# Last 256 tokens of the down projection with tokens on partitions, residual and row sums included

## The edit

R3T goes from 432 to 448, so 128 tokens of each half are left. These are computed with tokens on partitions: for each half h and each chunk c of 512 features, one PSUM bank gets 12 matmuls with the f16 activations as weights (128 tokens) and 512 columns of w_down moving, and then four f32 matmuls that add the residual, with a 128x128 block of `xrow` as weights and an f32 identity moving. To have 512 features side by side the eight w_down groups are put in SBUF in pairs at other places, and groups 2 and 3 change order (`dgrp`). The row sums come from `accum_out` of a ScalarE square over 512 features, and VectorE adds the four. The output is one VectorE operation per chunk from PSUM, (x * r) * g, with the gain `gB` broadcast to all partitions by a DMA, stored 512 features at a time. `fin0` of the rows is spread among the chunks.

```diff
-R3T = 432
+R3T = 448
...
-                return ([WR4D + (i + 1) % 4 * 6144 for i in range(4)] + A_OFF[0:4])[o_]
+                return ([WR4D + (i + 1) % 4 * 6144 for i in range(4)] + [A_OFF[i] for i in (0, 1, 3, 4)])[o_]
...
+        def dgrp(r, o_):
+            return 5 - o_ if r == 3 and o_ in (2, 3) else o_
...
+            if g == 0:
+                T.dma("sp", idt, cf_d[:, C_ID:C_ID + 128])
+            if g == 2:
+                T.dma("sp", gB, gn_d.partition_broadcast(128))
...
+        def tch(h, c):
+            ps = psb[TB[h][c]]
+            t0 = h * 576 + R3T
+            for k in range(2 * n3):
+                kh, kk = k // n3, k % n3
+                T.mm(ps, bslt[kk][:, 2 * kh + h, R3T:576], wpair[c][:, :, 256 * k:256 * k + 256], start=(k == 0), stop=False, skip=True)
+            for j in range(4):
+                T.mm(ps[:, 128 * j:128 * j + 128], xrow[4 * c + j][:, t0:t0 + 128], idt, start=False, stop=(j == 3), skip=True)
+
+        def tsq(h, c):
+            i = 4 * h + c
+            T.act(ych[i], psb[TB[h][c]], AF.Square, accum_out=ssq[:, i:i + 1])
+            if c:
+                T.tt("dve", rT[:, h:h + 1], ssq[:, i:i + 1], ssq[:, i - 1:i] if c == 1 else rT[:, h:h + 1], ALU.add)
+
+        def trs(h):
+            T.act(rT[:, h:h + 1], rT[:, h:h + 1], AF.Ln, bias=epsc, scale=1.0 / D)
+            T.act(rT[:, h:h + 1], rT[:, h:h + 1], AF.Exp, scale=-0.5)
+
+        def tout(h, c):
+            i = 4 * h + c
+            T.stt("dve", ych[i], psb[TB[h][c]], rT[:, h:h + 1], gB[:, 512 * c:512 * c + 512], ALU.mult, ALU.mult)
+            T.dma("sp", yl_d[h][:, 512 * c:512 * c + 512], ych[i])
...
-        for oc in range(16):
-            tmm(oc)
-            if oc == 0:
-                for h in range(2):
-                    fin_calc(h, a3[h], r3[h], R3T)
-            x3 = rowt(oc)
-            T.tt("dve", x3, hv(psb[2 + oc % 6][:, 0:R3W]), x3, ALU.add)
-            if oc == 1:
-                T.act(hv(accT[:, 0:R3W]), rowt(0), AF.Square)
-            if oc:
-                T.act(hv(sq3[oc % 3][:, 0:R3W]), x3, AF.Square)
-            if oc >= 2:
-                tacc(oc - 1)
-                fin0(oc - 2)
...
-        for e, d in ((0, (1, 2, 3)), (4, (5, 6, 7)), (8, (9, 10, 11)), (12, (13, 14, 15))):
-            last("pool", e)
-            for oc in d:
-                last("dve", oc)
-            T.dma("sp", yv[:, e:e + 4], yst[e // 4])
+        for h in range(2):
+            for c in range(4):
+                tch(h, c)
+                if (h, c) == (0, 0):
+                    for x in range(2):
+                        fin_calc(6 + x, a3[x], r3[x], R3T)
+                tsq(h, c)
+                if h:
+                    tout(0, c)
+                for oc in range(8 * h + 2 * c, 8 * h + 2 * c + 2):
+                    fin0(oc)
+            trs(h)
+        for c in range(4):
+            tout(1, c)
```

More of the change, by code:

```diff
@@ L326 @@
 X_OFF = [O_C + i * 4608 for i in range(2)] + [O_P + 37600 + i * 4608 for i in range(6)] + [O_Z + i * 4608 for i in range(8)]
-PC_OFF = [A_OFF[0] + 6144, A_OFF[1] + 6144, A_OFF[2] + 6144, A_OFF[2] + 7872, A_OFF[3] + 6144, A_OFF[4] + 6144, O_TL + 6144]
+PC_OFF = [o_ + 6144 for o_ in A_OFF]
 TA = ((0, 577), (289, 866))
@@ L369, in build_nc @@
         goa_d = DI("goa", (1024,))
+        gn_d = DI("gn", (D,))
         yt_d = DO("yt", (16, 128, 2 * R3T))
-        yl_d = DO("yl", (128, 16 * (1152 - 2 * R3T)))
+        yl_d = DO("yl", (2, 128, D))
         kw_d = DO("kw", (128, 512))
@@ L1741, in dload @@
             else:
-                wput(("d", i), V(dpos(r, o_), [512 * nk], F16), wd_d[r][o_])
+                wput(("d", i), V(dpos(r, o_), [512 * nk], F16), wd_d[r][dgrp(r, o_)])
         def dcast(o_):
@@ L1749, in dA @@
             return wslot[("d", i)].rearrange("p (k c) -> p k c", c=256)
-        SD_OFF = [O_P, O_P + 6144, A_OFF[4], O_TL]
+        SD_OFF = [O_P, O_P + 6144, A_OFF[2], O_TL]
         def dS(i):
@@ L1888, in build_nc @@
         pc = [V(o_, [R3T]) for o_ in PC_OFF]
-        a3, r3, sq3 = pc[0:2], pc[2:4], pc[4:7]
+        a3, r3, sq3 = pc[0:2], pc[2:4], pc[2:5]
         n3 = len(RND[3])
@@ L1918, in epost @@
             return post
+        idt = V(O_TL + 6144, [128])
+        gB = V(O_P, [D])
         bg.rate = 0.9
@@ L1924, in build_nc @@
                 bg.put(dsums(i + 2) + dsums(i + 3), 0.45, tag="D")
-            units = [(wA(dA(i + u), (0, n3), dS(i + u), False), lambda q, k: bslt[k][:, q, 0:R3T], R3T, epost(i + u - 24))
+            units = [(wA(dA(i + u), (0, n3), dS(i + u), False), lambda q, k: bslt[k][:, q, 0:R3T], R3T, epost(dgrp(3, i + u - 24)))
                      for u in range(2)]
@@ L1928, in build_nc @@
             bg.flush("D")
[L1930 to L1934, removed]
+            if g == 0:
+                T.dma("sp", idt, cf_d[:, C_ID:C_ID + 128])
+            if g == 2:
+                T.dma("sp", gB, gn_d.partition_broadcast(128))
+        wpair = [V(WR4D + 6144, [2, 3072], F16), V(WR4D, [4, 3072], F16)[:, 0:4:3],
+                 V(A_OFF[0], [2, 4032], F16), V(A_OFF[3], [2, 4032], F16)]
+        ych = [V(o_ + 2048 * i, [512]) for o_, n_ in ((O_P + 8192, 2), (A_OFF[2], 3), (O_TL, 3)) for i in range(n_)]
+        TB = ((2, 3, 4, 5), (0, 1, 6, 7))
+        ssq = small[:, 156:164]
+        rT = small[:, 164:166]
+        def tch(h, c):
[18 more added lines that the diff above has]
+            T.dma("sp", yl_d[h][:, 512 * c:512 * c + 512], ych[i])
         def fin0(oc):
@@ L1945, in fin0 @@
                   xrow[oc].rearrange("p (h c) -> p h c", h=2)[:, :, 0:R3T])
[L1947 to L1959, removed]
@@ L1961, in tacc @@
-        def tacc(oc):
-            T.tt("dve", accT[:, 0:R3W], accT[:, 0:R3W], sq3[oc % 3][:, 0:R3W], ALU.add)
-        for oc in range(16):
-            tmm(oc)
-            if oc == 0:
-                for h in range(2):
-                    fin_calc(h, a3[h], r3[h], R3T)
-            x3 = rowt(oc)
-            T.tt("dve", x3, hv(psb[2 + oc % 6][:, 0:R3W]), x3, ALU.add)
-            if oc == 1:
-                T.act(hv(accT[:, 0:R3W]), rowt(0), AF.Square)
-            if oc:
-                T.act(hv(sq3[oc % 3][:, 0:R3W]), x3, AF.Square)
-            if oc >= 2:
-                tacc(oc - 1)
-                fin0(oc - 2)
[L1978 to L1997, removed]
@@ L2127 @@
             "win": win, "wout": wout, "wg": wg, "wu": wu,
-            "cf": consts[half][0], "cb": consts[half][1], "goa": goa,
+            "cf": consts[half][0], "cb": consts[half][1], "goa": goa, "gn": np.ascontiguousarray(np.asarray(g_final, f32)),
         }
@@ L2158 @@
         yh = r["yt"].reshape(D, 2, R3T)
-        yl = r["yl"].reshape(128, 16, 2, 576 - R3T).transpose(1, 0, 2, 3).reshape(D, 2, 576 - R3T)
+        yl = r["yl"].reshape(2, 576 - R3T, D).transpose(2, 0, 1)
         y = np.concatenate([yh, yl], axis=2).reshape(D, 1152).T
```

## The computation

```python
def _rmsnorm(x, g):
    xf = x.astype(jnp.float32)
    y = xf * lax.rsqrt(jnp.mean(xf * xf, axis=-1, keepdims=True) + EPS) * g.astype(jnp.float32)
    return y.astype(x.dtype)

def _layer(...):
    ...
    h = _rmsnorm(x, g_ffn_norm)
    a, ffn_state = _causal_dwconv(h @ w_gate, ffn_prev, ffn_conv_w)
    x = x + (jax.nn.silu(a + ffn_conv_b) * (h @ w_up)) @ w_down
    return x, k, v, conv_state, ffn_state
...
y_prompt = _rmsnorm(yp, g_final)
y_sample = _rmsnorm(ys, g_final)
```

## Where the time went without the edit

| | |
|---|---|
| time, median of 3 runs | 1447.14 us |
| profiled execution: time / span of the slowest core | 1446.41 / 1445.4 us |
| spans of the 8 cores | 1440.1 to 1445.4 us |
| mean granted TensorE clock of the 8 cores | 0.987 to 0.990 of full speed |
| PE / DVE / ACT / POOL busy, share of the span | 96% / 68% / 42% / 36% |
| last slice of 40 (36 us): PE, DVE, ACT, POOL in tenths | 4, 8, 5, 6 |
| chain that ended last, whole span | PE 84%, DVE 7%, ACT 3% |

### One profiled run, no edit

How to read it: one execution, slowest core, us unless ns; L and a number is a source line. 1 busy time by engine, 2 the same in 40 slices (tenths; PEclk the granted TensorE clock), 3 DMA queues, 4 the chain that set the end, 5 groups by cost and what they waited for, 6 DMA issues and landing times.

```text
span 1445.4 us, 27771 instructions; the slowest of 8 cores (1440.1 to 1445.4 us)
## 1 busy us (share of the span) xinstructions
PE 1386.8 (96%) x11266; PEld 1052.1 (73%) x11266; DVE 977.3 (68%) x1602; ACT 601.8 (42%) x1338; POOL 517.3 (36%) x580
## 2 busy tenths in 40 slices
PE   7899999989999999999999999999999999999994
PEld 5656777657777777777777777777777777777453
DVE  3797784777536568876666766766667665566868
ACT  2626754565433326434443443443444222222245
POOL 1102341434655304232232232223224554556456
PEclk8999999999999999999999999999999999999997
DMA  9959799676998805967758758787434988395606
GB/s 193 230 97 140 111 132 152 92 113 127 257 189 203 204 19 130 180 124 154 134 116 157 132 115 159 129 155 121 70 84 115 313 206 182 64 244 91 104 6 257
DMA packets 51760, 209.59 MB, mean 145 GB/s; under 512 B 5488, under 2 KB 22384, under 8 KB 42096
## 3 DMA queue, kind: packets, MB, share of 16 engines
q0 software_dynamic: 15408, 98.92, 44.8%
q1 hardware_dynamic: 36224, 108.91, 26.4%
HBM read 267.51 MB, written 58.86 MB: 226 GB/s over the span
## 4 chain that ended last, share of the span: by engine, by line
PE 84%; DVE 7%; ACT 3%; DMA 2%; issue 2%; POOL 1%; ACTq 0%; POOLq 0%; DVEq 0%
PE psb L216 84%; DVE arena L241 6%; ACT arena L237 3%; DVE arena L260 1%; POOL arena L241 1%; DMA arena<-win 1%; DMA arena<-wg 1%; DMA arena<-wd 1%; ACT arena L265 0%; DVE arena L253 0%; PE psb L220 0%; DVE arena L275 0%; POOL arena L211 0%; POOL arena L279 0%; ACTq L176 0%
## 5 line engine op out<-in xcount | busy, mean ns | idle before, releaser
L216 PE MATMUL psb<-arena 128*128 128x288 f16 (+7 forms) x11194 | 1384.6, 285 | 42.0 <-DVE arena L241 17.5
L216 PEld LDWEIGHTS psb<-arena 128*128 128x128 f16 (+1 forms) x11194 | 1047.6, 98 | 373.7 <-DVE arena L241 24.0
L241 POOL TENSOR_TENSOR arena<-arena 128x288 f32<-128x288 f32 (+10 forms) x440 | 449.3, 1044 | 428.0 <-ACT arena L237 206.2
L241 DVE TENSOR_TENSOR arena<-psb,arena 128x288 f32<-128x288 f32 (+13 forms) x780 | 341.1, 453 | 357.0 <-PE psb L216 321.6
L241 DVE TENSOR_TENSOR arena<-arena 128x1024 f16<-128x1024 f16 (+15 forms) x619 | 488.2, 801 | 88.2 <-ACT arena L237 36.9
L265 ACT COPY arena<-psb 128x288 f32<-128x288 f32 (+3 forms) x587 | 229.5, 399 | 522.6 <-PE psb L216 471.3
L237 ACT ACTIVATE arena<-arena 128x1184 f32<-128x1184 f32 (+18 forms) x385 | 286.2, 780 | 228.1 <-DVE arena L241 183.6
L260 DVE SCALAR_TENSOR_TENSOR arena<-arena 128x1184 f32<-128x1184 f32 (+3 forms) x123 | 166.5, 1371 | 1.2 <-ACT arena L237 0.4
L211 POOL DMA_DIRECT2D arena<-wu x19 | 10.1, 531 | 235.7 <-PE psb L216 222.4
L237 ACT ACTIVATE arena<-psb,arena 128x256 bf16<-128x256 f32 (+6 forms) x171 | 66.9, 474 | 33.8 <-PE psb L216 33.6
L211 POOL DMA_DIRECT2D arena<-win x30 | 16.8, 574 | 122.3 <-PE psb L216 72.1
(11 more groups left out here) (15 smaller groups left out, 17.6 us busy)
## 6 DMA issues: line engine op xcount, KB each, us to landing
arena<-wg POOLq DMA_DIRECT2D x19, 1024.0 KB, 11.4
arena<-wu POOLq DMA_DIRECT2D x19, 1024.0 KB, 10.4
acs<-arena SPq DMA_DIRECT2D x16, 1008.0 KB, 9.0
arena<-acs SPq DMA_DIRECT2D x16, 1008.0 KB, 18.6
arena<-win POOLq DMA_DIRECT2D x14, 1024.0 KB, 12.5
arena<-wd POOLq DMA_DIRECT2D x16, 768.0 KB, 11.4
arena<-wcs SPq DMA_DIRECT2D x10, 1024.0 KB, 13.5
arena<-x2s SPq DMA_DIRECT2D x16, 576.0 KB, 16.0
```

What stands on the lines that cost most here:

```text
L216: return self.add("pe", lambda: nc.tensor.matmul(out, lhsT, rhs, start=start, stop=stop, **kw), [lhsT, rhs], [out])
L241: return self.add(eng, lambda: eo.tensor_tensor(out=out, in0=in0, in1=in1, op=op), [in0, in1], [out])
```

## Timing with the edit

The kernel needs nearly the same time, 0.3% less.

The changed kernel takes 1444.53 us, median of 10 runs; the kernel before took 1449.88 us in the runs beside it. The ratio is 0.997 with a 95% interval of 0.9957 to 0.9983: a small gain, 2 to 6 us. The profiled execution took 1444.62 us; its cores span 1437.0 to 1443.6 us, median 1440.6 (before: 1440.1 to 1445.4, median 1443.45).

The account below looks back on a forecast made before the run. TensorE was taken to bound the kernel to the end: tail from 1399.3 us, plus 21.1, 1.7 and 9 us, to near 1431; about 6 us of following work and a 3 us store gave span 1440. Predicted 1441 us, range 1435 to 1447.

Parts of the forecast that it names:

- My sum: Tail on TensorE from 1399.3 us: 21.1, 1.7 and 9 us, ending near 1431; then about 6 and 3 us, span 1440.
- The last store is smaller than that of before and lands 3 us after the last multiply: End of the tail: the last output store, smaller than before, was to take about 3 us.
- TensorE sets the end of the tail, since VectorE's 18 us of multiplies fit beside it: Tail: VectorE's 16 row multiplies at 0.76 us and eight similar chunk multiplies, some 18 us, fit beside the matmuls.
- The residual costs TensorE 32 f32 identity matmuls, some 9 us: Tail on TensorE: two f32 weight loads each, 12.1 us at 189 ns, estimated at 9 us because latency overlaps.
- The feared case: Tail: f32 weight loads do not overlap, each identity matmul costs 0.6 us, TensorE ends ten microseconds later; time 1450 us.
- The seven-product stage gets 2.3 us longer: Stage before the tail: 336 matmuls with 16 columns more, +2.3 us, moving the tail's start from about 1397 to 1399.3 us.

## Looking back

### Where the prediction failed, and what of it held

The main cause of the gain: before, VectorE had to add the residual, sum the squares and scale 12 of the 16 rows for the last tokens (GpSimd scaled the other four; the prediction had counted all 16 for VectorE), and worked on for over 17 us after TensorE's last tail matmul. With tokens on partitions VectorE is busy for 24.9 us after the seven-product stage instead of 37.3 (slowest cores). Counted from the end of that stage its last multiply came at 43.6 us before and comes at 35.8 us now, 7.8 us earlier. Of this the seven-product stage takes back 1.5 us (its 336 matmuls are 16 columns wider: 66.5 us instead of 65.0), and the output stores take back 3.1 us (7.3 us from the last multiply to the end instead of 4.2). What is left is 3.2 us by these terms and 2.9 us between the median core spans of the two profiles; the timed runs give a ratio of 0.997 (0.9957 to 0.9983), some 4 us. The forecast was 6 us. That the layout brings the gain and not the smaller remainder is shown: with the split moved alone and the old tail kept, the kernel got slower, 1450.4 beside 1445.8 us. One part of the 7.8 us was not tried by itself: the first VectorE row multiply starts 4.9 us after the stage instead of 8.1. In the traces TensorE no longer stands 1.5 us waiting for GpSimd's sum of squares, and VectorE no longer has adds of the last tokens in front.

Point by point. My sum, from the end of the seven-product stage, was 31.8 us of TensorE, 6 us to the last multiply and 3 us for the last store, 40.8 us together; measured were 28.7, 7.1 and 7.3 us, 43.1 together.

- *The last store is smaller than that of before and lands 3 us after the last multiply.* This is the step that failed and made the forecast gain too large: 7.3 us passed from the last multiply to the end, so the term was 4.3 us short. I had taken the landing of a store from the old profile, where the DMA engines were 60% busy. The change does not alter the bytes (9.44 MB), and they can only start once the scale for the first 448 tokens is known. With the VectorE work gone they are issued within 27.5 us instead of 34.0, and the DMA engines are over 90% busy in the second half of the tail. With 8 of the 16 row stores left out and all compute kept, the same last store ended the span 3.4 us after the last multiply.
- *TensorE sets the end of the tail, since VectorE's 18 us of multiplies fit beside it.* This step was wrong too, at a cost of 1.1 us: from TensorE's end to the last multiply 7.1 us passed where I had 6. I priced 16 row multiplies at the 0.76 us of the old tail. They took 1.21 us, 18.8 us in place of 12. GpSimd multiplied its own rows beside them in both kernels; what changed is which of the two begins first. In the old tail 14 of the 16 began before GpSimd's and took 0.66 us; in the new one 11 began with a GpSimd multiply or during one and took 0.9 to 1.6 us. So VectorE paces the end of the tail, from 22.5 us after the stage on: with the identity matmuls left out TensorE ended 6.5 us earlier and the last multiply only 1.8 us.
- *The residual costs TensorE 32 f32 identity matmuls, some 9 us.* Too much: without them TensorE ends 6.5 us earlier, 0.20 us each. The f32 weight loads of 191 ns lie mostly beside the matmuls. The feared case, 0.6 us each and a time of 1450 us, did not come.
- *The seven-product stage gets 2.3 us longer.* Somewhat too much: 1.5 us. (Its end came 2.4 us later in this pair of profiles, 1397.9 instead of 1395.5 us, but four other profiles with the same stage have it at 1394.7 to 1395.7: what happens ahead of the stage shifts it by that much.)

So the tail now has two limits that end within a few microseconds of each other. Cut the compute (no residual, no row multiplies on VectorE) and the last multiply comes 8.5 us earlier, the end 2.1 us. Cut half of the row stores and the end comes 3.9 us earlier. Cut both and it comes 11.6 us earlier. My sum went along the compute chain alone; it put the span at 1440 us, and the slowest core took 1443.6 (median 1440.6). The time of 1441 us forecast was 3.5 us under the 1444.53 measured; the direction and the range held. That it came so near is in part luck: TensorE's part was put 3.1 us too long, which hid most of the 4.3 us that the last store was put too short.

The Trainium skill, "SBUF — State Buffer", section "Who interferes with whom", says that a VectorE instruction with two SBUF inputs reads the second through an interface that it shares with GpSimd, and so contends with a GpSimd instruction that reads SBUF; it calls the shared pair of ports an exclusive lock. The trace agrees: an add of one column with both operands in SBUF took 1.08 us where it began during a GpSimd multiply, ending within 0.02 us of it, and 0.16 us without, while the chunk multiply with one operand in PSUM took 0.74 us beside one and without.

What stays open: why the full queue moves some 300 GB/s in the later part of the tail when single slices reach 370 to 380. With half the bytes in as many pieces the queue was relieved as well (4.4 us from the last multiply to the end instead of 7.3), so the number of pieces is not the limit. Whether the size of the pieces (1792 and 2048 B), the row pitch of the new output or the other seven cores storing at the same time set it was not tried. The Trainium skill, "DMA: Bandwidth & Descriptors", section "Where 436 GB/s comes from", gives some 358 GB/s a core as the limit of HBM, half of what a stack gives its two cores; single slices here lie above that and the mean of the loaded part below, so no run here shows that limit.

### What to carry to other kernels

When a change takes work off the engine that paced the end, ask what was hidden under that pace: here the output stores, which had run at 60% and then became a limit of their own. The landing time of a transfer read from a profile holds the load on its queue in that profile: the same 256 KB store landed after 2.2 us and after 6.5. Before a tail is shortened, divide the bytes that are still to be stored by the rate the queue has shown when full, from the moment the first of them can start. Here the stores alone, with the compute cut, took 31.9 us for 9.44 MB; started 8.5 us after the stage they would at that rate all have landed after some 40 us, not before, and the compute chain alone had been forecast to end at 38. And the time of a two-operand VectorE operation is worth reading together with what GpSimd does beside it: the same multiply took 0.67 us when it began first and about 1.5 us when it began while a GpSimd multiply ran.

### What the runs showed of the hardware that was not expected

- An elementwise VectorE operation on one column with both operands in SBUF can take 1.08 us instead of 0.16 us, when it begins during a GpSimd multiply.
- Shortening VectorE's operations from 288 to 256 columns and lengthening others from 432 to 448 made the old tail 2.7 us longer: 9 of the 16 row multiplies in place of 2 then began during a GpSimd multiply, and the mean went from 762 to 1169 ns.
- An f32 128x128 matmul onto a fresh weight block cost 0.20 us in a row of f16 matmuls, with weight loads shown at 191 ns each and two loads per matmul.
- With no engine computing any more, the stores went on at 260 to 370 GB/s with the DMA engines full, no faster than beside the compute.
